# One decoder layer on 8 cores: first norm's roots between the w_in issues, w_out ahead of the sample's states, other slots in the first two stages

## The chip, the cores and the metric

The kernel runs on the 8 cores of one Trainium2 chip, one of the 8 prompt sequences and 16 of the 128 decode samples on each. The metric is the device time in microseconds of the slowest core. Lower is better.

## The reference, cut to what matters

```
xn = rmsnorm(x, g1);  xr, gr, q, k, v = split(xn @ w_in)          # 1024 -> 512 + 512 + 512 + 128 + 128
xc = causal_conv4(xr);  r, i = sigmoid(blockdiag(xc))
h_t = a_t * h_{t-1} + sqrt(1 - a_t^2) * (i * xc);  rec = h * gelu(gr)    # a = exp(-8 r softplus(-lambda))
att = window attention (self + 128 tokens, 8 heads, 2 kv heads, a sink per head)
h = x + concat(rmsnorm(rec), rmsnorm(att)) @ w_out
y = rmsnorm(h + w_down(silu(hn @ w_gate) * (hn @ w_up))),  hn = rmsnorm(h)
```

A prompt has 2048 tokens of width 1024, the hidden width is 2816. The same layer is computed for 16 samples of one token, with their own convolution and recurrence states and key/value caches.

## The kernel before, in words

A core treats its prompt as four tiles `u` of 512 tokens, each of four blocks `s` of 128. The program has stages `t` from -1 to 4. Stage -1 does everything of tile 0 up to its FFN; stage `t` runs the FFN of tile `t` (68 weight units, one a slot) beside the front part of tile `t + 1`. Five instruction streams are emitted: `pe`, `act`, `dve`, `pool`, `sp`. All five walk the same list, `timetable(t)`: a table (`PLACED`, `STAGE_AT`, `STARTS`) gives each step of each task a slot, steps are sorted by slot (inside a slot by the task's first slot), and each engine takes its own steps in this order. A slot is no time: it only sets the order on each engine, and semaphores do the rest.

The names that matter, in stage -1 (104 slots):

- `norm n1 0 s`: first norm of block `s`: square and sum on ACT (L1015), root on POOL (`power`, L1473 and L1476: a multiply-add and a `pow`), scaling on DVE into `XN` (L1223), eight transposes on PE (L686), copy with the gain into `XT1` on DVE (L1208). `norm n1 1 s` is the same for tile 1, `n2` the second norm, `sn` the sample's.
- `WIN`: w_in in 14 chunks, loaded and cast by 14 transfers that POOL issues ahead of its walk (L1568), with `BDA`, `BDX` and `MASK` among them. Chunks 0, 1, 10, 11 are the recurrence's input, 8, 9, 12, 13 its gate, 2 k, 3 v, 4 to 7 q. `chunk` (L696) is eight matmuls of 128x512. `warm` (L895) are two matmuls on chunk 0 with no use for the result.
- `rg 0 a`: recurrence for channel blocks `a`, `a + 1`: `xr` (PE), `ev` (ACT, L1046), `conv` (DVE, L1257), `xcb` (ACT, L1058), `r`, `i` (PE), `tr` (ACT, L1063), `ti` (ACT, L1068 to L1074), `ti2` (DVE, L1269), `beta` (ACT, L1078), `gx` (ACT, L1084), `u` (POOL, L1500), `hs` (DVE scan, L1275), `rec` (POOL, L1507). ACT loads a table (1.28 us) when it passes from tanh and exp to the square root of `beta`, to the gelu of `gx`, and back.
- `att 0 m`: half a block of attention: scores (PE, step 0), maxima (DVE L1300, step 1), exp (ACT L1095, step 2), the sink's exp (ACT L1101) and transposes (PE L774) in step 3, copy (DVE L1310, step 4), values (PE L782, step 5), division (DVE L1316 to L1325, step 6). `tail`: attention's norm (step 2 is DVE L1333, step 3 PE L791). `rstat`: the recurrence's norm.
- `woutc k`: w_out's chunk `k`, loaded by SP (`load_w`) into one of three staging buffers, is multiplied by the gain on DVE (L1230). Chunks 3 to 7 are loaded after chunk `k - 3` is scaled. `wout` step 0 (L802) and step 1 (L811): the output projection, its recurrent half first.
- `lead n`: load of the FFN's weight unit `n` by POOL (L1544, 256 KB after the cast, the shape of a w_in chunk). `xstg`: tile 1's rows by SP. `cache`: key and value caches.

SP waits for chunk 8 of w_in before it issues anything after the first tile's rows:

```
        sp.wait_ge(*after(f"l_win{WIN_ORDER[8]}"))
        e.dma_start(out=SMALL[:, 0:192], ...)     # the sample's convolution states
        e.dma_start(out=SMALL[:, 192:256], ...)   # and its recurrence state
        for n in range(3):
            load_w(n)
```

Of the kernel before, what the change touches and what calls it, by code (L numbers as in the profile page):

```python
# [176 lines left out]
WARM = (0, 10, 11, 13, 15, 2, 3, 4, 7, 8)  # L177

PLACED = {(-1, 'att', 0, 0): (26, 28, 30, 32, 34, 34, 34),
          (-1, 'att', 0, 1): (28, 30, 32, 34, 36, 38, 40),  # L180
          (-1, 'att', 0, 2): (39, 41, 43, 47, 49, 51, 53),
          (-1, 'att', 0, 3): (39, 41, 43, 47, 49, 51, 53),
          (-1, 'att', 0, 4): (48, 50, 52, 54, 64, 64, 66),
          (-1, 'att', 0, 5): (50, 54, 56, 58, 64, 68, 68),
          (-1, 'att', 0, 6): (60, 62, 64, 66, 68, 70, 72),
          (-1, 'att', 0, 7): (64, 66, 68, 70, 72, 74, 76),
          (-1, 'cache'): (80,),
          (-1, 'gains'): (74,),
          (-1, 'kv', 0): (20, 22, 24, 28, 30),
          (-1, 'kv', 1): (99, 103, 103, 103, 103),  # L190
          (-1, 'lead', 0): (91,),
          (-1, 'lead', 1): (74,),
          (-1, 'lead', 2): (54,),
          (-1, 'lead', 3): (66,),
          (-1, 'lead', 4): (70,),
          (-1, 'lead', 5): (65,),
          (-1, 'lead', 6): (78,),
          (-1, 'lead', 7): (91,),
          (-1, 'lead', 8): (92,),
# [32 lines left out]
          (-1, 'warm', 0): (26,),  # L232
          (-1, 'warm', 10): (3,),
          (-1, 'warm', 11): (1,),
          (-1, 'warm', 13): (1,),
          (-1, 'warm', 15): (12,),
          (-1, 'warm', 2): (7,),
          (-1, 'warm', 3): (3,),
          (-1, 'warm', 4): (10,),
          (-1, 'warm', 7): (8,),  # L240
          (-1, 'warm', 8): (3,),
          (-1, 'wout', 0, 0): (76, 78, 84),
          (-1, 'wout', 0, 1): (80, 80, 84),
# [10 lines left out]
          (-1, 'xstg', 1, 0): (24,),  # L254
          (-1, 'xstg', 1, 1): (8,),
          (-1, 'xstg', 1, 2): (18,),
          (-1, 'xstg', 1, 3): (15,),
# [15 lines left out]
          (0, 'att', 1, 1): (16, 18, 18, 19, 22, 23, 24),  # L273
          (0, 'att', 1, 2): (20, 20, 21, 22, 23, 24, 26),
          (0, 'att', 1, 3): (25, 25, 26, 27, 30, 31, 33),
          (0, 'att', 1, 4): (35, 36, 37, 38, 39, 39, 41),
          (0, 'att', 1, 5): (37, 38, 39, 40, 40, 41, 44),
          (0, 'att', 1, 6): (44, 45, 46, 47, 48, 50, 50),
          (0, 'att', 1, 7): (47, 48, 49, 52, 52, 53, 53),
# [146 lines left out]
def emit(nc, T, places):  # L426
# [1040 lines left out]
    def pool_program(e):  # L1467
# [98 lines left out]
        pool.wait_ge(*after("l_res1", 0))  # L1566
        for n, ch in enumerate(WIN_ORDER):
            e.dma_start(out=WIN[:, ch, :, :].rearrange("p k j -> p (k j)"), in_=win_d[ch]).then_inc(*landed(f"l_win{ch}"))  # L1568
            if n == 3:
                e.dma_start(out=BDA[:].rearrange("p c j -> p (c j)"), in_=bd_d[0].rearrange("p c j -> p (c j)")).then_inc(*landed("l_bda"))  # L1570
                e.dma_start(out=BDX[:].rearrange("p c j -> p (c j)"), in_=bd_d[1].rearrange("p c j -> p (c j)")).then_inc(*landed("l_bdx"))
            if n == 5:
                e.dma_start(out=MASK[:], in_=mask_d).then_inc(*landed("l_mask"))
# [5 lines left out]
    def sp_program(e):  # L1579
# [113 lines left out]
        sp.wait_ge(*after(f"l_win{WIN_ORDER[8]}"))  # L1693
        e.dma_start(out=SMALL[:, 0:192], in_=sct_d.rearrange("p j b -> p (j b)")).then_inc(*landed("l_sst"))
        e.dma_start(out=SMALL[:, 192:256], in_=h0t_d.rearrange("p c b -> p (c b)")).then_inc(*landed("l_sst"))
        for n in range(3):
            load_w(n)
        walk(e, {"woutc": woutc, "cache": cache, "gains": gains, "copies": copies, "smp": smp, "norm": norm, "xres": xres, "xstg": xstg, "kv": kv, "att": att, "wout": wout, "ffn": ffn})
# [126 lines left out]
```

## Time and profile before

| | |
|---|---|
| time, median of 3 runs | 772.19 us (771.18 to 772.98) |
| time of the profiled execution | 771.46 us |
| its span on the slowest core (core 2) | 769.9 us; the others 766.9 to 769.4 |
| PE busy | 720.1 us (94%) |
| DVE, ACT, POOL busy | 447.5, 342.0, 198.8 us |
| DMA moved | 127.75 MB, 166 GB/s |

The profile is of one execution, and times in its rows are microseconds from the span's start. The time of that execution is its span and 1.6 us around it. A row of the timeline gives start, busy time, engine, line, operation, output and inputs, count, and in brackets the idle time before it with what ended it.

### The profile page before, as it was taken

The numbers are of one execution on the slowest core, as the hardware profiler recorded it, in microseconds if no ns is written. First come the engines' busy times: TensorE is split into PE (matmuls) and PEld (weight loads), VectorE is DVE, ScalarE is ACT, GpSimd is POOL, SyncE is SP. The second block draws the span as 40 slices with busy tenths as digits, with TensorE's granted clock in tenths as the row PEclk, the third lists the DMA queues.
The fourth block names the chain that finished last, engine by engine and source line by source line (L and its number), as shares of the span: only waits on it lengthen the run. The fifth ranks groups of instructions, "written<-read, shape, count | busy, mean of one in ns | idle before, by whom it ended". The sixth has DMA issues, their size and how long they took to land.

```text
span 769.9 us, 14798 instructions; the slowest of 8 cores (766.9 to 769.9 us)
## 1 busy us (share of the span) xinstructions
PE 720.1 (94%) x4644; PEld 355.3 (46%) x4644; DVE 447.5 (58%) x886; ACT 342.0 (44%) x642; POOL 198.8 (26%) x383
## 2 busy tenths in 40 slices
PE   1886699999989999999999999999999999999995
PEld 0433455545444545444555555544444444444442
DVE  0658874576577564666477563486575655523335
ACT  3198843765554342483744441457732423100102
POOL 4213732252534242223162230113130012000001
PEclk9998999999999999999999999999999999999999
DMA  7972546879998986598678585378964666845542
GB/s 162 161 257 58 137 108 142 155 143 195 203 209 148 208 163 127 131 227 230 163 160 220 129 187 151 100 212 231 178 204 111 154 141 173 261 130 171 152 131 114
DMA packets 74027, 127.75 MB, mean 166 GB/s; under 512 B 20336, under 2 KB 23824, under 8 KB 73792
## 3 DMA queue, kind: packets, MB, share of 16 engines
q1 hardware_dynamic: 56816, 97.12, 42.8%
q0 software_dynamic: 17136, 29.70, 26.5%
q8 instruction: 39, 0.64, 0.3%
q14 instruction: 36, 0.29, 0.1%
HBM read 127.35 MB, written 28.12 MB: 202 GB/s over the span
## 4 chain that ended last, share of the span: by engine, by line
PE 82%; DVE 6%; issue 4%; ACT 4%; POOL 3%; DMA 1%; DVEq 0%; SPq 0%; POOLq 0%; ACTq 0%
PE FB L842 36%; PE FB L871 18%; PE MB L696 8%; PE MB L811 6%; PE FB L860 1%; PE MB L686 1%; PE FB L696 1%; PE MB L822 1%; PE MB L774 1%; DMA RES<-xp 1%; ACT P L1095 1%; POOL WIN L1568 1%; PE MB L768 1%; PE MB L710 1%; PE MB L782 1%
## 5 line engine op out<-in xcount | busy, mean ns | idle before, releaser
L842 PE MATMUL FB<-XT,WF 128*128 128x512 bf16 x1408 | 320.1, 379 | 0.5 <-DVE RES L1360 0.4
L842 PEld LDWEIGHTS FB<-XT,WF 128*128 128x128 bf16 x1408 | 134.5, 98 | 158.1 <-issue 5.3
L871 PE MATMUL FB<-WF,FFT 128*128 128x512 bf16 x660 | 152.5, 380 | 0.1
L1127 ACT ACTIVATE TH<-FB 128x512 f32<-128x512 f32 x88 | 52.6, 598 | 172.5 <-PE FB L842 171.9
L1351 DVE SCALAR_TENSOR_TENSOR TH<-TH,FB 128x512 f32<-128x512 f32 x88 | 60.3, 685 | 98.7 <-PE FB L842 91.8
L1544 POOL DMA_DIRECT2D WF<-w_ffn x102 | 58.4, 573 | 179.5 <-PE FB L842 54.5
L871 PEld LDWEIGHTS FB<-WF,FFT 128*128 128x128 bf16 x660 | 61.9, 98 | 71.9 <-issue 4.3
L696 PE MATMUL MB<-XT,WIN 128*128 128x512 bf16 x336 | 78.6, 379 | 0.0
L1473 POOL TENSOR_SCALAR SM<-SM 128x1 f32<-128x1 f32 (+1 forms) x68 | 17.7, 261 | 230.1 <-ACT JUNK L1015 212.6
L1360 DVE TENSOR_TENSOR RES<-FB,RES 128x512 f32<-128x512 f32 x64 | 42.4, 690 | 50.7 <-PE FB L871 46.1
L1353 DVE SCALAR_TENSOR_TENSOR FFT<-FB,TH 128x512 bf16<-128x512 f32 x88 | 60.9, 692 | 9.4
L1015 ACT ACTIVATE JUNK<-RES 128x1024 bf16<-128x1024 f32 x36 | 37.9, 1054 | 57.5 <-DVE RES L1360 28.4
L1095 ACT ACTIVATE P<-MB,SM 128x256 bf16<-128x256 f32 (+1 forms) x114 | 44.1, 470 | 23.2 <-DVE SM L1296 23.0
L1296 DVE CUSTOM_DVE_ANT_0 MB<-MB,MASK,NSINK 128x256 f32<-128x256 f32 x96 | 40.8, 486 | 15.2 <-PE MB L768 15.2
L696 PEld LDWEIGHTS MB<-XT,WIN 128*128 128x128 bf16 x336 | 32.0, 98 | 36.3 <-issue 0.2
L1476 POOL TENSOR_TENSOR SM<-SM,PW 128x1 f32<-128x1 f32 (+1 forms) x68 | 43.0, 633 | 10.1
L1342 DVE SCALAR_TENSOR_TENSOR RES<-MB,SM,RES 128x512 f32<-128x512 f32 x27 | 20.0, 748 | 23.9 <-PE MB L811 23.9
L1524 POOL TENSOR_TENSOR SM<-SM,COLS 128x4 f32<-128x4 f32 x32 | 10.3, 321 | 90.3 <-DVE SM L1296 69.2
L1266 DVE SCALAR_TENSOR_TENSOR XC<-XR,COLS,XC 128x512 f32<-128x512 f32 x36 | 27.1, 751 | 4.7 <-DVE XC L1266 0.9
L811 PE MATMUL MB<-WOUT,ATT 128*128 128x512 bf16 x108 | 27.8, 380 | 0.0
L1226 DVE SCALAR_TENSOR_TENSOR XN<-RES,SM,GB 128x1024 bf16<-128x1024 f32 x16 | 20.5, 1281 | 10.7 <-PE MB L686 5.9
L811 PE MATMUL MB<-WOUT,REC 128*128 128x512 bf16 x96 | 24.6, 379 | 0.0
(278 smaller groups left out, 838.2 us busy)
## 6 DMA issues: line engine op xcount, KB each, us to landing
WF<-wf_scr SPq DMA_DIRECT2D x162, 256.0 KB, 3.1
WF<-w_ffn POOLq DMA_DIRECT2D x94, 256.0 KB, 6.0
wf_scr<-WF SPq DMA_DIRECT2D x64, 256.0 KB, 6.8
RES<-xp SPq DMA_DIRECT2D x16, 512.0 KB, 7.5
y_p<-RES SPq DMA_DIRECT2D x16, 512.0 KB, 6.6
XSTG<-xp SPq DMA_DIRECT2D x9, 512.0 KB, 6.7
RES<-w_out SPq DMA_DIRECT2D x8, 512.0 KB, 6.3
WIN<-w_in POOLq DMA_DIRECT2D x14, 256.0 KB, 14.6
```

Of the source, the lines that this page charges most:

```text
L696: ins = e.matmul(ps[:, :], WIN[:, ch, c, :], XT1[key[1] % 2][:, c, :], start=(c == 0), stop=(c == 7))
L811: ins = e.matmul(ps[:, :], x, WOUT[:, c, dh * 512:(dh + 1) * 512], start=(c == 0), stop=(c == 7))
L842: ins = e.matmul(FB[ib][:, :], w, XT2[:, c, :], start=(c == 0), stop=(c == 7))
L871: ins = e.matmul(FB[s][:, :], FFT[:, fl * 512 + s * 128:fl * 512 + (s + 1) * 128], w, start=(fl == 0), stop=(fl == HF - 1))
L1095: e.activation(P[m % 2][:, hc * 256 + no_prev(u, m // 2):(hc + 1) * 256], MB.of(("sc", u, m, hc // 2))[:, (hc % 2) * 256 + no_prev(u, m // ...
L1127: e.activation(TH[:, f % 2, :], FB[2 * fl % 4][:, :], AF.Tanh, scale=0.5).then_inc(*done("th", t, f))
L1296: e.tensor_tensor_reduce(sc, sc, MASK[:, :], scale=-1.0, scalar=NSINK[:, 4 * cp + hc:4 * cp + hc + 1], op0=ALU.add, op1=ALU.min, accum_out ...
L1351: e.scalar_tensor_tensor(TH[:, f % 2, :], TH[:, f % 2, :], 1.0, FB[(2 * fl + 1) % 4][:, :], ALU.add, ALU.mult).then_inc(*done("thu", t, f))
L1353: e.scalar_tensor_tensor(FFT[:, fl * 512:(fl + 1) * 512], FB[2 * fl % 4][:, :], 0.5, TH[:, f % 2, :], ALU.mult, ALU.mult).then_inc(*done(" ...
L1360: e.tensor_tensor(x, FB[s][:, :], x, ALU.add).then_inc(*done("add", t, h, dh, s))
L1476: e.tensor_tensor(dst, src, col if n == 1 else col.broadcast_to([src.shape[0], n]), ALU.pow).then_inc(*done(names[1], *key))
L1544: e.dma_start(out=WF[:, n % NW, 0:width(n)], in_=wf_d[n % UNITS, :, 0:width(n)]).then_inc(*landed(*unit_landed(n)))
```

## The change

POOL no longer issues the 14 chunks in one run ahead of its walk. Each is a step `wload` with a slot, in the order 4, 0, 2, gates, 5, mask, 1, 6, 3, 7, 8, 10, 12, 9, 13, 11. The roots of blocks 0, 1 and 2, and 3 stand between them: after chunk 4, after the gates, and after chunk 6; the sample's root stands ahead of chunk 11. SP's w_out loads 0 to 2 (`rest`, still after chunk 8) come ahead of the sample's states (`states`, slot 32). Four of the `lead` loads (5, 4, 2, 3) move from slots 54 to 70 to slots 22 to 28, right behind chunk 11 in POOL's stream. `WARM` has 8 members instead of 10. On DVE, `woutc 0` and `woutc 1` both stand behind `att.1(0,0)` and ahead of `ti2_a` and `att.1(0,1)`; before, `woutc 0` was ahead of `att.1(0,0)` and `woutc 1` behind `ti2_b`. On ACT the second `beta` and `gx` follow the sink's exp of `att 0 5`; before, that exp stood between them. On PE `wout.0(0,0)` moves ahead of `att.5(0,7)` and `tail.3(0,0)`. In stage 0 the sample's steps 4 to 7 move to slots 0 to 4, `tail 1 1` moves from slots 42 to 45 to slots 37 to 40, and others move by a few slots.

```diff
-WIN_ORDER = (0, 1, 2, 4, 5, 3, 6, 7, 8, 9, 10, 11, 12, 13)
+GATES, BAND = 14, 15
+LOADS = (0, 1, 2, 4, GATES, 5, 3, BAND, 6, 7, 8, 9, 10, 11, 12, 13)
...
-WARM = (0, 10, 11, 13, 15, 2, 3, 4, 7, 8)
+WARM = (0, 13, 14, 15, 2, 3, 4, 7)
...
-          (-1, 'lead', 2): (54,),
-          (-1, 'lead', 3): (66,),
-          (-1, 'lead', 4): (70,),
-          (-1, 'lead', 5): (65,),
+          (-1, 'lead', 2): (28,),
+          (-1, 'lead', 3): (28,),
+          (-1, 'lead', 4): (27,),
+          (-1, 'lead', 5): (22,),
...
-          (-1, 'norm', 'n1', 0, 0): (0, 2, 4, 6, 6),
-          (-1, 'norm', 'n1', 0, 1): (2, 2, 4, 7, 9),
-          (-1, 'norm', 'n1', 0, 2): (5, 6, 8, 10, 12),
-          (-1, 'norm', 'n1', 0, 3): (5, 6, 8, 10, 12),
+          (-1, 'norm', 'n1', 0, 0): (0, 0, 0, 0, 1),
+          (-1, 'norm', 'n1', 0, 1): (2, 2, 2, 5, 7),
+          (-1, 'norm', 'n1', 0, 2): (2, 2, 2, 5, 8),
+          (-1, 'norm', 'n1', 0, 3): (3, 8, 8, 10, 15),
...
-          (-1, 'woutc', 0): (24,),
-          (-1, 'woutc', 1): (33,),
+          (-1, 'woutc', 0): (28,),
+          (-1, 'woutc', 1): (28,),
...
+        for n, ch in enumerate(LOADS):
+            task(n // 4, 1, "wload", ch)
+        task(4, 1, "rest")
+        task(12, 1, "states")
...
+        def wload(_, ch):
+            pool.wait_ge(*after("l_res1", 0))
+            if ch < GATES:
+                e.dma_start(out=WIN[:, ch, :, :].rearrange("p k j -> p (k j)"), in_=win_d[ch]).then_inc(*landed(f"l_win{ch}"))
...
+        def rest(_):
+            sp.wait_ge(*after(f"l_win{LOADS[10]}"))
+            for n in range(3):
+                load_w(n)
+
+        def states(_):
+            e.dma_start(out=SMALL[:, 0:192], in_=sct_d.rearrange("p j b -> p (j b)")).then_inc(*landed("l_sst"))
+            e.dma_start(out=SMALL[:, 192:256], in_=h0t_d.rearrange("p c b -> p (c b)")).then_inc(*landed("l_sst"))
```

## Rows read from the trace of the kernel before

**Rows 1.** The page's first line.
```profile
span 769.9 us, 14798 instructions; the slowest of 8 cores (766.9 to 769.9 us)
```

**Rows 2.** Busy time by stretch: engines (instructions), PE clock, DMA share, GB/s.
```profile
40.00:93.00 53.00, 38.01 (x354) 19.38 (x352) 41.07 (x88) 48.26 (x97) 21.36 (x33) 0.94 0.51 153
...
93.00:123.06 30.06, 29.80 (x201) 16.24 (x202) 19.50 (x27) 13.98 (x24) 11.43 (x24) 0.94 0.58 126
...
66.00:70.00 4.00, 3.57 (x25) 1.29 (x23) 3.47 (x11) 3.91 (x8) 1.24 (x4) 0.50 0.00 0
...
93.00:97.00 4.00, 3.75 (x15) 1.62 (x16) 2.48 (x6) 2.61 (x6) 3.31 (x8) 0.62 0.54 68
...
207.00:249.00 42.00, 39.92 (x252) 18.59 (x251) 29.67 (x77) 18.34 (x39) 19.25 (x37) 1.00 0.95 181
```

**Rows 3.** Timeline of PE: first matmuls, first output projection, first FFN unit.
```profile
17.30 3.57 PE L895 MATMUL MB<-WIN 128*128 128x512 bf16 x8 [17.30 <-DMA WIN<-w_in]
...
29.30 3.61 PE L696 MATMUL FB<-XT,WIN 128*128 128x512 bf16 x16 [1.82 <-DVE XT L1208]
...
93.03 0.38 PE L791 MATMUL FB<-IDB,O 128*128 128x128 bf16 x4 [0.86 <-DVE O L1333]
...
122.90 1.89 PE L842 MATMUL FB<-XT,WF 128*128 128x512 bf16 x8
```

**Rows 4.** Timeline of POOL: w_in's first issues, then the first and last root.
```profile
10.67 2.38 POOL L1568 DMA_DIRECT2D WIN<-w_in  x4 [8.84 <-DMA RES<-xp]
...
19.97 0.19 POOL L1473 TENSOR_SCALAR SM<-SM 128x1 f32<-128x1 f32 x1
20.31 0.56 POOL L1476 TENSOR_TENSOR SM<-SM,PW 128x1 f32<-128x1 f32 x1
...
23.83 1.00 POOL L1476 TENSOR_TENSOR SM<-SM,PW 128x1 f32<-128x1 f32 x1
```

**Rows 5.** Issue to landing: w_in's 14 chunks, w_out's first and second.
```profile
DMA to landing us min/median/max: 6.5/14.6/21.4
...
RES<-w_out SPq DMA_DIRECT2D x1, 512.0 KB, 8.3
...
RES<-w_out SPq DMA_DIRECT2D x1, 512.0 KB, 9.5
```

**Rows 6.** Timeline of SP: what it issues after chunk 8 of w_in.
```profile
33.39 0.35 SPq L1694 DMA_DIRECT2D RES<-sct  x1
...
34.55 1.60 SPq L1584 DMA_DIRECT2D RES<-w_out  x3
```

**Rows 7.** Queues at 33.3-36 and 41-44 us; landing of the weight load issued at 97.3.
```profile
q0 software_dynamic: 265, 0.48, 112.8%
...
q1 hardware_dynamic: 268, 0.98, 102.0%
...
WF<-w_ffn POOLq DMA_DIRECT2D x1, 256.0 KB, 10.4
```

**Rows 8.** Timeline of DVE in stage -1.
```profile
42.95 0.76 DVE L1230 TENSOR_SCALAR WOUT<-RES,COLS 128x1024 bf16<-128x1024 f32 x1 [4.00 <-DMA RES<-w_out]
...
63.27 2.46 DVE L1257 SCALAR_TENSOR_TENSOR XR<-FB,COLS,XR 128x511 f32<-128x511 f32 x3 [0.73 <-ACT XR L1046]
...
80.12 1.27 DVE L1275 TENSOR_TENSOR_SCAN XT<-GB,HCAR,XT 128x512 f32<-128x512 f32 x1
...
92.34 0.55 DVE L1333 TENSOR_SCALAR O<-O,SM 128x512 bf16<-128x512 f32 x1 [0.72 <-POOL SM L1517]
```

**Rows 9.** Timeline of ACT in stage -1.
```profile
46.76 1.14 ACT L1095 ACTIVATE P<-MB,SM 128x128 bf16<-128x128 f32 x4
...
50.08 0.60 ACT L1095 ACTIVATE P<-MB,SM 128x128 bf16<-128x128 f32 x2
...
65.81 0.62 ACT L1058 CAST XCB<-XR 128x512 bf16<-128x512 f32 x1 [1.94 <-DVE XR L1257]
...
77.62 1.28 ACT L1101 ACT_TABLE_LOAD   x1
```

More of the change, by code:

```diff
@@ new lines @@
+PLACED = {(-1, 'att', 0, 0): (27, 28, 31, 32, 34, 34, 34),
+          (-1, 'att', 0, 1): (29, 30, 36, 36, 36, 38, 40),
+          (-1, 'att', 0, 2): (31, 41, 43, 46, 49, 52, 53),
+          (-1, 'att', 0, 3): (36, 41, 43, 46, 49, 55, 55),
+          (-1, 'att', 0, 4): (42, 50, 55, 56, 64, 64, 66),
+          (-1, 'att', 0, 5): (45, 50, 56, 56, 64, 66, 68),
+          (-1, 'att', 0, 6): (60, 62, 64, 67, 67, 68, 72),
+          (-1, 'att', 0, 7): (64, 66, 68, 69, 72, 74, 76),
+          (-1, 'cache'): (80,),
+          (-1, 'gains'): (70,),
+          (-1, 'kv', 0): (24, 26, 26, 26, 34),
+          (-1, 'kv', 1): (103, 103, 103, 103, 103),
+          (-1, 'lead', 0): (84,),
+          (-1, 'lead', 1): (64,),
+          (-1, 'lead', 2): (28,),
+          (-1, 'lead', 3): (28,),
+          (-1, 'lead', 4): (27,),
+          (-1, 'lead', 5): (22,),
+          (-1, 'lead', 6): (78,),
+          (-1, 'lead', 7): (83,),
+          (-1, 'lead', 8): (84,),
[15 rows of a table added]
@@ L215 @@
           (-1, 'q', 0, 2): (24, 26),
[3 rows of a table removed]
[3 rows of a table added]
           (-1, 'q', 1, 2): (95, 103),
           (-1, 'q', 1, 3): (99, 103),
[2 rows of a table removed]
-          (-1, 'rstat', 0): (68, 70, 72),
+          (-1, 'rest'): (8,),
+          (-1, 'rg', 0, 0): (16, 18, 20, 20, 20, 27, 20, 22, 22, 23, 23, 25, 25, 27, 26, 29, 29, 31, 30, 33, 31, 33, 39, 40, 41, 40, 43, 46, 45, 54),
+          (-1, 'rg', 0, 2): (40, 42, 42, 44, 44, 46, 44, 46, 46, 51, 48, 49, 49, 51, 52, 53, 53, 55, 53, 57, 55, 54, 57, 59, 61, 63, 63, 65, 65, 67),
+          (-1, 'rstat', 0): (67, 70, 70),
@@ L226 @@
           (-1, 'smp', 2): (70,),
-          (-1, 'smp', 3): (78,),
-          (-1, 'tail', 0, 0): (69, 69, 73, 75, 75),
+          (-1, 'smp', 3): (74,),
+          (-1, 'states'): (32,),
+          (-1, 'tail', 0, 0): (66, 69, 73, 74, 77),
           (-1, 'tail', 0, 1): (72, 74, 76, 78, 80),
@@ L231 @@
           (-1, 'tail', 0, 3): (76, 78, 80, 82, 84),
[L232 to L243, printed above, removed]
+          (-1, 'warm', 0): (16,),
+          (-1, 'warm', 13): (9,),
+          (-1, 'warm', 14): (9,),
+          (-1, 'warm', 15): (30,),
+          (-1, 'warm', 2): (5,),
+          (-1, 'warm', 3): (11,),
+          (-1, 'warm', 4): (12,),
+          (-1, 'warm', 7): (11,),
+          (-1, 'wload', 0): (2,),
+          (-1, 'wload', 1): (6,),
+          (-1, 'wload', 10): (8,),
+          (-1, 'wload', 11): (21,),
+          (-1, 'wload', 12): (8,),
+          (-1, 'wload', 13): (12,),
+          (-1, 'wload', 14): (2,),
+          (-1, 'wload', 15): (5,),
+          (-1, 'wload', 2): (2,),
+          (-1, 'wload', 3): (8,),
+          (-1, 'wload', 4): (0,),
+          (-1, 'wload', 5): (5,),
+          (-1, 'wload', 6): (7,),
+          (-1, 'wload', 7): (8,),
+          (-1, 'wload', 8): (8,),
+          (-1, 'wload', 9): (10,),
+          (-1, 'wout', 0, 0): (73, 78, 84),
+          (-1, 'wout', 0, 1): (76, 80, 84),
           (-1, 'wout', 0, 2): (84, 84, 88),
-          (-1, 'wout', 0, 3): (86, 86, 88),
-          (-1, 'woutc', 0): (24,),
-          (-1, 'woutc', 1): (33,),
-          (-1, 'woutc', 2): (53,),
+          (-1, 'wout', 0, 3): (84, 86, 88),
+          (-1, 'woutc', 0): (28,),
+          (-1, 'woutc', 1): (28,),
+          (-1, 'woutc', 2): (48,),
           (-1, 'woutc', 3): (54,),
@@ L253 @@
           (-1, 'woutc', 7): (76,),
[L254 to L257, printed above, removed]
+          (-1, 'xstg', 1, 0): (20,),
+          (-1, 'xstg', 1, 1): (21,),
+          (-1, 'xstg', 1, 2): (14,),
+          (-1, 'xstg', 1, 3): (21,),
           (0, 'adds', 0, 0, 0, 0): (28,),
@@ L272 @@
           (0, 'att', 1, 0): (10, 11, 13, 14, 15, 15, 17),
[L273 to L279, printed above, removed]
[1 row of a table removed]
+          (0, 'att', 1, 1): (16, 18, 19, 19, 22, 23, 25),
+          (0, 'att', 1, 2): (20, 20, 20, 22, 23, 24, 26),
+          (0, 'att', 1, 3): (25, 25, 31, 31, 31, 32, 34),
+          (0, 'att', 1, 4): (35, 36, 37, 38, 39, 41, 41),
+          (0, 'att', 1, 5): (37, 38, 39, 40, 40, 42, 44),
+          (0, 'att', 1, 6): (44, 45, 47, 47, 48, 50, 52),
+          (0, 'att', 1, 7): (47, 48, 49, 52, 53, 53, 53),
[1 row of a table added]
           (0, 'norm', 'n1', 2, 1): (43, 44, 45, 49, 51),
[1 row of a table removed]
[1 row of a table added]
           (0, 'norm', 'n1', 2, 3): (57, 60, 61, 65, 67),
[1 row of a table removed]
[1 row of a table added]
           (0, 'norm', 'n2', 1, 1): (56, 56, 57, 59, 60),
           (0, 'norm', 'n2', 1, 2): (57, 57, 59, 59, 60),
[4 rows of a table removed]
-          (0, 'rstat', 1): (34, 36, 37),
-          (0, 'smp', 10): (12,),
[4 rows of a table added]
+          (0, 'rstat', 1): (34, 35, 37),
+          (0, 'smp', 10): (13,),
           (0, 'smp', 11): (13,),
           (0, 'smp', 12): (19,),
-          (0, 'smp', 13): (20,),
-          (0, 'smp', 14): (14,),
+          (0, 'smp', 13): (21,),
+          (0, 'smp', 14): (13,),
           (0, 'smp', 15): (21,),
@@ L318 @@
           (0, 'tail', 1, 0): (36, 37, 38, 39, 40),
-          (0, 'tail', 1, 1): (42, 43, 44, 45, 45),
+          (0, 'tail', 1, 1): (37, 38, 39, 40, 40),
           (0, 'tail', 1, 2): (44, 45, 48, 49, 51),
-          (0, 'tail', 1, 3): (55, 56, 57, 58, 60),
+          (0, 'tail', 1, 3): (55, 56, 57, 58, 59),
           (0, 'wout', 1, 0): (42, 42, 43),
@@ L324 @@
           (0, 'wout', 1, 2): (51, 51, 54),
-          (0, 'wout', 1, 3): (62, 62, 63),
+          (0, 'wout', 1, 3): (62, 62, 66),
           (0, 'xres', 1, 0): (26,),
-          (0, 'xres', 1, 1): (30,),
+          (0, 'xres', 1, 1): (42,),
           (0, 'xres', 1, 2): (23,),
@@ L891, in warm @@
         def warm(_, n):
-            pe.wait_ge(*after(f"l_win{WIN_ORDER[0]}"))
+            pe.wait_ge(*after(f"l_win{LOADS[0]}"))
             ps = take(("warm", n), "warm", n)
             for _ in range(2):
-                ins = e.matmul(ps[:, :], WIN[:, WIN_ORDER[0], 0, :], WIN[:, WIN_ORDER[0], 0:4, :], start=True, stop=True)
+                ins = e.matmul(ps[:, :], WIN[:, LOADS[0], 0, :], WIN[:, LOADS[0], 0:4, :], start=True, stop=True)
             ins.then_inc(*done("warm", n))
@@ L1544, in load @@
             e.dma_start(out=WF[:, n % NW, 0:width(n)], in_=wf_d[n % UNITS, :, 0:width(n)]).then_inc(*landed(*unit_landed(n)))
+        def wload(_, ch):
+            pool.wait_ge(*after("l_res1", 0))
+            if ch < GATES:
+                e.dma_start(out=WIN[:, ch, :, :].rearrange("p k j -> p (k j)"), in_=win_d[ch]).then_inc(*landed(f"l_win{ch}"))
+            if ch == GATES:
+                e.dma_start(out=BDA[:].rearrange("p c j -> p (c j)"), in_=bd_d[0].rearrange("p c j -> p (c j)")).then_inc(*landed("l_bda"))
+                e.dma_start(out=BDX[:].rearrange("p c j -> p (c j)"), in_=bd_d[1].rearrange("p c j -> p (c j)")).then_inc(*landed("l_bdx"))
+            if ch == BAND:
+                e.dma_start(out=MASK[:], in_=mask_d).then_inc(*landed("l_mask"))
         def lead(k, n):
@@ L1565, in pool_program @@
         e.memset(VTOK[:, :, :, 64:65], 1.0).then_inc(*done("kvinit"))
[L1566 to L1573, printed above, removed]
         pool.wait_ge(*after("pw", 1))
-        walk(e, {"norm": norm, "rg": rg, "rstat": rstat, "att": att, "tail": tail, "smp": smp, "lead": lead, "ffn": ffn})
+        walk(e, {"wload": wload, "norm": norm, "rg": rg, "rstat": rstat, "att": att, "tail": tail, "smp": smp, "lead": lead, "ffn": ffn})
     def sp_program(e):
@@ L1692, in sp_program @@
         e.dma_start(out=XSMP[:, :], in_=xs_d).then_inc(*landed("l_xsmp"))
[L1693 to L1698, printed above, removed]
+        walk(e, {"rest": rest, "states": states, "woutc": woutc, "cache": cache, "gains": gains, "copies": copies, "smp": smp, "norm": norm, "xres": xres, "xstg": xstg, "kv": kv, "att": att, "wout": wout, "ffn": ffn})
         for s in range(4):
```

31 lines of the change are left out of this document (8 added, 23 removed), and 44 rows, old and new, of the table PLACED.

## The prediction

> **What bounds the kernel now.** I read the windows by stage first, then the timelines of the engines up to 125 us. The span is 769.9 us [rows 1], the execution took 771.46 us, so 1.56 us lie around the span; the median of the three runs is 0.73 us above this execution. The reader is to see two regimes. From 93 us on PE is full: 29.80 of 30.06 us up to 123, and in stage 0 only the stretch 207 to 249 shows a loss, 2.08 us [rows 2]. Whatever PE is asked to do after 93 us is paid in full, and what is saved ahead of 93 us is saved at the end. From 40 to 93 us PE has 38.01 of 53 us, ACT 48.26 and DVE 41.07 [rows 2]: there ACT and DVE pass the work to each other, and PE waits. Before that, PE's first projection starts at 29.30 us behind the last `XT1` copy, though w_in's first chunk was there at 17.30 [rows 3]. So three dates matter: 29.30, the first `tail.3` at 93.03 (from where PE is dense), and the first FFN unit at 122.90 [rows 3].
>
> **Step 1, the roots.** POOL's first issue is at 10.67, behind the wait for the second block, which stays. Four issues take 2.38 us, 0.55 us each after a first of 0.8 [rows 4]. The first root starts at 19.97 and takes 0.19, a gap, and 0.56, so 0.9 us; the last, whose `pow` took 1.00 us, ends at 24.83 [rows 4]. After the change nine issues and four roots lie between 10.67 and the end of the last root: 9 x 0.55 + 0.25 = 5.2 us and 4 x 0.9 to 1.3 = 3.6 to 5.2 us, so it ends at 19.5 to 21.1, 4 to 5 us earlier. In the trace of before the first projection starts 4.5 us behind the last root (29.30 less 24.83), because two copies queue; the last block then comes alone (scaling 0.75, transposes 0.6, copy 1.2), 2.9 us with gaps. `XT1` is whole at about 23.3 and PE's first projection starts at about 24.2, after the warm matmuls that stand ahead of it: **5.1 us earlier**. It isn't cut short by w_in: its transfers land 6.5 us after the first issue and up to 21.4 us after the last [rows 5], because a backlog is served one by one: 17.2 for the first, 33.3 for the ninth, when SP's wait ended [rows 6], so 1.74 us a chunk with the gates and the mask counted by size (16.1 us for 9.25), and 1.64 up to the last at 40.6. A POOL issue that comes 1 to 4 us later still finds the backlog 5 us and more deep. Chunk 1 (fifth chunk, gates and mask ahead) lands at about 26.2 and is wanted at 27.7; the slack is smallest there.
>
> **Step 2, up to the first exp.** Eight projections of 1.73 us (a 16-matmul group of 3.61 is two, overlapping [rows 3]), a wait of about 1 us for `xcb`, and `r`, `i`: the first scores end at 40.6, 4 us earlier than before. ACT has by then a table load, two `tr`, two `ti`, four q copies; `att.2(0,0)` starts at about 43.2 against 46.76 [rows 9].
>
> **Step 3, the wait that I expect in its place.** The second exp, `att.2(0,1)`, needs `att.1(0,1)` on DVE, and now `woutc 0` and `woutc 1` stand ahead of it. Before, `woutc 0` already waited 4.00 us for its load and started at 42.95, harmlessly; the first load was issued at 34.55 [rows 8, 6] and landed 8.3 us later, the second 9.5 us after its issue, at 44.6 [rows 5]. Why so late: from 33.3 to 36 us the software queue (POOL's transfers) had 265 packets and 112.8% of the engines, and the hardware queue (SP's) has no row, though SP had issued at 33.39 [rows 7, 6]. The hardware queue gets all engines from 41 us, when w_in is through. In the other direction the weight load issued at 97.3, just behind 1.5 MB of SP's, took 10.4 us [rows 7]. So what is issued first is served first. The four `lead` loads are now issued at about 24.5 to 27 us, ahead of w_out's at 33.4, and are of w_in's shape: 4 x 1.64 to 1.74 = 6.6 to 7.0 us. The states (128 KB in short rows) no longer stand ahead, which gives back about 1.1 us. `woutc 1` lands at 44.6 + 6.8 - 1.1 = 50.3, is scaled by 51.1, then come `ti2_a` 0.69 and `att.1(0,1)` 0.95: `att.2(0,1)` starts at about 52.9, against 50.08 [rows 9]. ACT stands idle from 44.3; **the 5.1 us of step 1 are gone and 2.8 us are owed**. Behind the DVE wait also stand `ti2_b` and the first copies for PE, so PE idles about 8 us.
>
> The Trainium skill ("DMA: Bandwidth & Descriptors", section on queues, rings and completion order) says that each DMA engine takes turns between the queues that have work. By that rule w_out would have had half of the engines from 33.4 us and there would be no wait at all; the row of 33.3 to 36 us disagrees, and its outcome is among the rivals.
>
> **Step 4, to the second pair's convolution.** ACT's order from `att.2(0,1)` to `ev_b` is unchanged and it has no idle time there: `conv_b` starts at 63.27 + 2.8 = 66.1 [rows 8].
>
> **Step 5, to the second scan (80.12).** ACT wins the 1.94 us at `xcb_b`, which `tr_a` now fills, and one table load of 1.28 us, as the sink's exp no longer stands between `beta` and `gx` [rows 9]; ACT is back at about +0.4. DVE has the same work as before in that stretch, of 16.85 us [rows 8], with about 1.2 us of gaps to lose: the scan comes at 81.7, **+1.6**.
>
> **Step 6, to the first `tail.3` (93.03).** Before, DVE waited 0.72 us for POOL's `rstat` at 92.34 [rows 8]; with `tail.0` and the gram earlier it does not. DVE's own work from the scan is about 11.5 us: `tail.2` at 93.2, PE's `tail.3` at about 94.2, **+1.2**.
>
> **Step 7, what PE has left.** `wout.0(0,0)` (8 matmuls, 1.73 us) and one group of transposes (0.45) were done ahead of it in idle time: **-2.2**. Before, PE ran at a granted clock of 0.62 from 93 to 97 us, and of 0.50, the 1.2 GHz level, from 66 to 70 [rows 2], each time after gaps in its work; full speed would have saved 1.9 us on the matmuls of the first. The low level will come again after the gaps of step 3, which ACT and DVE cover; whether it comes at 93 is open (0 to 1.9), and I take **-0.8**. Then nothing up to the first FFN unit: the fill (tile 1's projections) is as before, and the last second norm has about 8.3 us from its `wout`, of which it needs 7.5.
>
> **Step 8, stage 0.** 2.08 us of idle time [rows 2] can be won, as `tail 1 1` comes 5 slots earlier; an equal new stall can appear, as the tile's last `n2` comes one slot later: -2.1 to +1.7, I take **-0.7**. The sample's steps 4 to 7 fall where PE is full and wait for nothing that is late. Two `warm` fewer lie in idle time: 0; so do the later stages, whose tables stay.
>
> **Sum:** +1.2 - 2.2 - 0.8 - 0.7 = -2.5 us, so 769.0 us against this execution, and 769.6 against the median (0.6 above, as with the runs shown). Bounds of this case: landing of `woutc 1` 1 us either way, clock 0 to -1.9, stage 0 -2.1 to +1.7: 766 to 772.5.
>
> **Rivals.**
> - *The DVE wait is carried to the end* (slower). If DVE sets the pace all along, what ACT wins in step 5 is off the path, and the projection moved in step 7 meets rec or w_out late: 772.19 + 2.8 = 775.0. For it: DVE 41.07 of 53 us, with real waits few. Against: 2.2 us of PE work do leave the dense part. It decides if steps 5 and 7 give under 1.3 us together, or if the second w_out load lands after 52.
> - *The queues share*, so no DVE wait: the hardware queue alone moves 0.98 MB in 3 us [rows 7], so two w_out loads take 3.2 us, 6.4 at half rate, and with 2 us to start and land they are there at 42; `att.2(0,1)` starts at 47.0, 3.1 us earlier than before instead of 2.8 later, and everything behind it follows by 5.9 us: 763.7. Against: [rows 7], both directions.
> - *Gains and losses cancel*: the landing at 51.3, the clock low again at 93, nothing in stage 0: 769.6 + 1.0 + 0.8 + 0.7 = 772.1. For it: each is as likely as not.
> - *The roots bring nothing forward*, as chunk 1 or chunk 5 lands late: by up to 3 us this costs nothing more, since step 3 swallows the early start anyway; it is the forecast again.
>
> **How the numbers follow.** Forecast 0.52, shared queues 0.12, cancelled 0.18, carried 0.18. A measurement of this kernel can tell 0.2%, 1.5 us, from no change. The forecast's own range has some 0.05 within this: faster 0.59, within 0.2% 0.23, slower 0.18. The range leaves a tenth out at each side: below, most of the shared case; above, the worse half of the carried case: 764.5 to 774.5.
>
> **What would show it.** Right: first L696 at about 24 us; the longest DVE wait of stage -1 at L1230 for `w_out`, ending near 50 us; the second exp near 53; one ACT table load fewer; PE idle from 46 to 54; first FFN unit at 120 to 121.5. Wrong: w_out landing by 45 us (shared queues), a first FFN unit later than 123, or a PE loss in stage 0 above 2.1 us.

## The result and the profile after

In runs that alternate with the kernel before, the changed kernel takes 0.9959 of its time, 95% interval 0.9943 to 0.9975: about 769.0 us, 3.2 us less. A second set of such runs gave 0.9954 (0.9942 to 0.9966). Cores of a die that ran at a lower clock are left out of all comparisons, which leaves cores 4 to 7 and no ratio for the first set of experiments below. The profiled execution took 768.30 us. The forecast was 769.6, in a range of 764.5 to 774.5, with 0.59 for faster. So the size and the sign came true; the way there did not: step 3 failed, steps 4 and 7 were in part wrong, and two errors of opposite sign cancelled.

The page's first line of the changed kernel:

```profile
span 766.8 us, 14697 instructions; the slowest of 8 cores (762.8 to 766.8 us)
```

Its windows follow (same columns as in [rows 2]; two stretches end at its own dates, 91.83 for the first `tail.3`, 119.86 shortly behind the first FFN unit's start).

```profile
0.00:40.00 40.00, 21.05 (x132) 11.49 (x135) 14.88 (x23) 14.91 (x26) 18.25 (x43) 1.00 0.88 163
40.00:91.83 51.83, 39.17 (x345) 21.01 (x347) 41.86 (x88) 44.15 (x93) 20.29 (x31) 0.90 0.60 167
91.83:119.86 28.03, 26.91 (x201) 15.18 (x201) 19.47 (x27) 13.68 (x24) 10.94 (x22) 1.00 0.62 143
60.00:64.00 4.00, 3.25 (x23) 2.00 (x23) 2.48 (x4) 3.50 (x11) 1.41 (x2) 0.61 0.20 69
93.00:97.00 4.00, 3.04 (x23) 1.52 (x22) 3.42 (x6) 1.78 (x4) 3.24 (x7) 1.00 0.00 0
```

Before, the first 40 us were:

```profile
0.00:40.00 40.00, 19.39 (x124) 9.79 (x125) 14.21 (x23) 10.26 (x19) 14.92 (x39) 1.00 0.93 165
```

From 40 us to the first `tail.3` ACT is busy for 4.1 us less than in [rows 2], but it has no less to do: 4.65 us more of its work are done ahead of 40 us. PE's low clock now falls at 60 to 64 us (0.61), where ACT and DVE set the pace, and no longer at 93 to 97, where it was 0.62.

PE's dates on its timeline (start, length): the first projection, the output projection that was hoisted, the first `tail.3`, the first FFN unit.

```profile
25.22 1.89 PE L717 MATMUL MB<-XT,WIN 128*128 128x512 bf16 x7
...
90.08 1.67 PE L823 MATMUL FB<-WOUT,REC 128*128 128x512 bf16 x7
91.59 0.41 PE L803 MATMUL MB<-VTOK,PTS 128*128 128x65 bf16 x8
91.83 0.39 PE L812 MATMUL MB<-IDB,O 128*128 128x128 bf16 x4
...
119.71 1.25 PE L863 MATMUL FB<-XT,WF 128*128 128x512 bf16 x5
```

Against [rows 3] the first projection is 4.1 us earlier, the first `tail.3` 1.2 us and the first FFN unit 3.2 us: the early start shrinks and grows again. One core of one execution can be 1 us off, so the table has the medians over the eight cores, each core's date read from its own timeline, in two profiled executions of the changed kernel.

| date (us) | before | changed | changed, second set |
|---|---|---|---|
| first projection | 28.12 | 23.55 | 23.62 |
| second scan | 79.02 | 77.67 | 77.08 |
| first `tail.3` | 91.92 | 91.66 | 92.06 |
| first FFN unit | 121.70 | 119.19 | 119.27 |
| next stage's first unit | 297.36 | 294.33 | 294.39 |

POOL's timeline in the changed kernel, with its roots between the issues:

```profile
10.88 0.77 POOL L1570 DMA_DIRECT2D WIN<-w_in  x1 [9.05 <-DMA RES<-xp]
11.73 0.19 POOL L1494 TENSOR_SCALAR SM<-SM 128x1 f32<-128x1 f32 x1
...
20.43 0.56 POOL L1497 TENSOR_TENSOR SM<-SM,PW 128x1 f32<-128x1 f32 x1
...
27.16 2.13 POOL L1565 DMA_DIRECT2D WF<-w_ffn  x4
```

SP's, at w_out's loads:

```profile
33.38 1.47 SPq L1607 DMA_DIRECT2D RES<-w_out  x3
```

Then the queues (packets, MB, share of the 16 engines), q0 for POOL's transfers and q1 for SP's: the first row is all there is from 33 to 36 us, the next pair 36 to 41, then 41 to 44, then 44 to 48, with the landing of w_out's and of tile 1's rows:

```profile
q0 software_dynamic: 282, 0.51, 106.4%
...
q0 software_dynamic: 300, 0.55, 75.4%
q1 hardware_dynamic: 146, 0.55, 30.6%
...
q0 software_dynamic: 132, 0.24, 50.5%
q1 hardware_dynamic: 133, 0.49, 50.0%
...
q0 software_dynamic: 182, 0.33, 50.5%
q1 hardware_dynamic: 181, 0.65, 49.7%
...
RES<-w_out SPq DMA_DIRECT2D x3, 512.0 KB, 12.1
...
XSTG<-xp SPq DMA_DIRECT2D x1, 512.0 KB, 20.1
```

This is neither of the two orders that I had weighed. For the first 3 to 4 us the hardware queue gets nothing, as in [rows 7]. From then on the two queues move the same number of packets: 132 and 133, 182 and 181. Four `lead` loads stand in the software queue, and w_out doesn't wait for them to end.

DVE's timeline around the wait of step 3 (idle time before, and what ended it, in brackets):

```profile
44.01 0.75 DVE L1251 TENSOR_SCALAR WOUT<-RES,COLS 128x1024 bf16<-128x1024 f32 x1
45.92 0.75 DVE L1251 TENSOR_SCALAR WOUT<-RES,COLS 128x1024 bf16<-128x1024 f32 x1 [1.16 <-DMA RES<-w_out]
```

ACT's timeline beside it:

```profile
45.42 1.12 ACT L1116 ACTIVATE P<-FB,SM 128x128 bf16<-128x128 f32 x4
...
48.30 1.14 ACT L1116 ACTIVATE P<-MB,SM 128x128 bf16<-128x128 f32 x4 [1.66 <-DVE SM L1323]
...
55.85 1.06 ACT L1036 ACTIVATE JUNK<-XSTG 128x1024 bf16<-128x1024 f32 x1 [1.27 <-DMA XSTG<-xp]
```

The wait is there, but it ends at 45.92 and not near 50, and the second exp starts at 48.30, not 52.9. Before it was 50.08 [rows 9]. ACT's last row is a second wait that the forecast didn't have: the rows of tile 1 come late too. And PE, which the forecast had idle from 46 to 54 us, is busy for 6.20 of these 8 us.

### The profile page after: what moved, and what is told of

Read it like the earlier page. It is cut to its first block, busy times and chain, and to the rows that moved or that the text cites. A ratio compares the mean times of both kernels' runs of the same rounds, so it can differ in the third digit from the quotient of the medians.

```text
span 766.8 us, 14697 instructions; the slowest of 8 cores (762.8 to 766.8 us)
## 1 busy us (share of the span) xinstructions
PE 713.1 (93%) x4557; PEld 357.0 (47%) x4640; DVE 449.2 (59%) x886; ACT 340.1 (44%) x640; POOL 201.3 (26%) x383
## 3 DMA queue, kind: packets, MB, share of 16 engines
HBM read 127.35 MB, written 28.12 MB: 203 GB/s over the span
## 4 chain that ended last, share of the span: by engine, by line
PE 74%; DMA 8%; issue 6%; DVE 6%; ACT 3%; POOL 2%; SPq 0%; DVEq 0%; POOLq 0%; ACTq 0%
PE FB L863 34%; PE FB L892 16%; PE MB L717 7%; PE MB L832 6%; DMA XSTG<-xp 4%; DMA PTS<-P 2%; DMA WIN<-w_in 1%; PE FB L881 1%; PE MB L843 1%; PE MB L707 1%; DMA RES<-xp 1%; ACT P L1116 1%; PE MB L795 1%; PE MB L803 1%; DVE XC L1287 1%
## 5 line engine op out<-in xcount | busy, mean ns | idle before, releaser
L863 PE MATMUL FB<-XT,WF 128*128 128x512 bf16 x1366 | 315.0, 379 | 3.2 <-issue 0.8
L892 PE MATMUL FB<-WF,FFT 128*128 128x512 bf16 x640 | 148.9, 379 | 1.1
L717 PE MATMUL MB<-XT,WIN 128*128 128x512 bf16 x337 | 81.2, 385 | 0.8 <-ACT GX L1105 0.5
L1116 ACT ACTIVATE P<-MB,SM 128x256 bf16<-128x256 f32 (+1 forms) x110 | 43.0, 473 | 27.2 <-DVE SM L1317 25.4
L707 PE MATMUL MB<-IDB,XN 128*128 128x128 bf16 (+1 forms) x208 | 16.4, 225 | 16.4 <-DVE XN L1244 16.4
L832 PE MATMUL MB<-WOUT,ATT 128*128 128x512 bf16 x101 | 26.2, 379 | 0.2
```

Source lines behind the costliest of these rows:

```text
L717: ins = e.matmul(ps[:, :], WIN[:, ch, c, :], XT1[key[1] % 2][:, c, :], start=(c == 0), stop=(c == 7))
L832: ins = e.matmul(ps[:, :], x, WOUT[:, c, dh * 512:(dh + 1) * 512], start=(c == 0), stop=(c == 7))
L863: ins = e.matmul(FB[ib][:, :], w, XT2[:, c, :], start=(c == 0), stop=(c == 7))
L892: ins = e.matmul(FB[s][:, :], FFT[:, fl * 512 + s * 128:fl * 512 + (s + 1) * 128], w, start=(fl == 0), stop=(fl == HF - 1))
L1116: e.activation(P[m % 2][:, hc * 256 + no_prev(u, m // 2):(hc + 1) * 256], MB.of(("sc", u, m, hc // 2))[:, (hc % 2) * 256 + no_prev(u, m // ...
```

## Experiments

There are twelve runs in three sets, each set beside the kernel before; `changed_again` and `leads_late_again` repeat a kernel. The number given is the mean of the core spans over the executions of a kernel, less that of before in the same set (768.55, 768.3 and 768.5 us). In the first set the spans and medians are those of cores 4 to 7. The changed kernel itself stands at -4.1 (second set).

### First set

**leads_late**: tile 1's four early `lead` loads back in the slots of before.

```
-          (-1, 'lead', 2): (28,),
-          (-1, 'lead', 3): (28,),
-          (-1, 'lead', 4): (27,),
-          (-1, 'lead', 5): (22,),
+          (-1, 'lead', 2): (54,),
+          (-1, 'lead', 3): (66,),
+          (-1, 'lead', 4): (70,),
+          (-1, 'lead', 5): (65,),
```

> The changed kernel with its four early FFN weight loads back in the slots of the kernel before (54 to 70). Theory A (queues take turns once SP's transfers flow, and the four loads hold up w_out and tile 1's rows): the DVE wait for w_out's second load (0.5 to 2.7 us by core in the changed kernel) and ACT's wait for tile 1's rows (0.5 to 1.6 us) vanish, the second recurrence scan comes 1 to 1.5 us earlier than 77.7 (median of the cores), and the time falls by about 1 us. Theory B (what is issued first is served first, step 3 of the prediction): w_out's second load lands 6 us earlier, and the time falls by 4 to 6 us. Theory C (ACT and DVE set the pace, the waits lie in their slack): no change within 0.4 us.

-5.9 us. None of the four cores waits for w_out or for tile 1's rows; the first FFN unit is at 116.1. The early loads seem to cost something, 1.8 us against the changed kernel of another set; the third set has this kernel again.

**roots_behind**: all of w_in's issues ahead of the roots, the chunks in the order of the changed kernel; the other steps of the first norm as changed.

```
-LOADS = (0, 1, 2, 4, GATES, 5, 3, BAND, 6, 7, 8, 9, 10, 11, 12, 13)
+LOADS = (4, 0, 2, GATES, 5, BAND, 1, 6, 3, 7, 8, 10, 12, 9, 13, 11)
...
-          (-1, 'wload', 0): (2,),
+          (-1, 'wload', 0): (0,),
... (15 such pairs of lines)
```

> The changed kernel with all w_in issues, in the same order, ahead of the roots of the first norm, all else as changed. Theory A (the early start is worth only part of its 4.6 us, since the DVE and ACT waits for transfers take the rest): first projection back at 28, the waits for w_out and for tile 1's rows gone, time up by 1.5 to 3 us. Theory B (the early start is swallowed whole by the DVE wait, step 3 of the prediction): no change within 0.5 us. Theory C (the early start is what the change gains): up by 3.5 us or more, the time of the kernel before or above.

+2.0 us, first projection at 32.1 where before has 28.0. That is no clean undo: the norm's other steps, moved together, now queue behind late roots. It says how much a wrong place costs, not what the right one brings; `roots_late` below is the clean one.

**wout_back**: `wout.0(0,0)` back from slot 73 to 75.

> The changed kernel with the first half of the first output projection (8 matmuls, 1.73 us) back behind the first transposes of attention's tail, as before. Theory A (step 7: it was done in idle time of PE): the first of these transposes 1.2 us earlier, the first FFN unit 1 to 1.7 us later, time up by 1 to 1.7 us. Theory B (the transposes wait for it, so it only changed places): no change within 0.3 us.

-3.9 us: the same as changed. On PE's timeline of core 6 the projection now stands behind `tail.3`:

```profile
88.64 0.41 PE L803 MATMUL FB<-VTOK,PTS 128*128 128x65 bf16 x8
88.88 0.39 PE L812 MATMUL FB<-IDB,O 128*128 128x128 bf16 x4
89.39 1.89 PE L823 MATMUL MB<-WOUT,REC 128*128 128x512 bf16 x8
```

The stretch from `tail.3` to the first FFN unit is 28.6 us there (medians of cores 4 to 7), 27.2 in the changed kernel, 29.8 before. What the hoist saves in that stretch it adds directly ahead of it: the stretch from the second scan to `tail.3` is 12.5 us here, against 13.8 and 14.6 in the changed kernel's two executions and 12.9 before (medians of the same cores). L823 at 90.08 in the changed kernel's timeline shows how: it ends where L803 and `tail.3` start.

**stage0_back**: all of stage 0's slots as before.

> The changed kernel with the whole of stage 0's table as before; stage -1 as changed. Theory A (stage 0 lost 1.35 us less on most cores): stage 0 from first FFN unit to the next stage's takes 175.7 us again instead of 174.3, time up by 1.3 us. Theory B (the difference belongs to stage -1's end): no change within 0.4 us.

-2.1 us, and stage 0 takes 177.9 us against 175.0 and 175.8 in the changed kernel's two executions and 176.0 before (same cores). In its own set it is 1.8 us slower than `wout_back`. Behind the new stage -1 the old table no longer fits. PE's longest waits in it, on core 5 (total, times, longest):

```profile
PE MB L812 <- DVE XT L1229: 2.2, 1, 2.2
PE MB L789 <- ACT P L1116: 0.5, 1, 0.5
```

### Second set

**changed_again**: the changed kernel.

> The changed kernel as it is, beside the others of this series. All theories: 3 to 3.5 us below the kernel before; first projection at 23 to 25.6 by core, first FFN unit near 119, stage 0 174 to 175 us on most cores.

0.9954 (0.9942 to 0.9966), -4.1 us.

**roots_only**: the kernel before, with only w_in's issues and the first norm's steps as changed, and five `warm` steps two to four slots later. The sample's states stay ahead of w_out, the loads late, `woutc 0` ahead of the first maxima.

> The slots of the kernel before in both stages, with its late weight loads and the states ahead of w_out; only the w_in issues and the first norm's roots and copies stand as in the changed kernel. Theory A (the early start passes as far as transfers let it; here DVE must scale w_out's first chunk, which lands near 41, ahead of the first maxima, so only 1 to 2 of the 4.6 us get through): first projection near 23.5, DVE waits 6 us or more for w_out's first load, first FFN unit and time 1 to 2 us earlier than before. Theory B (ACT and DVE fill all up to 93 us, so the start passes nearly whole): 3.5 us or more below before. Theory C (nothing passes): no change within 0.4 us.

1.0010 (1.000 to 1.002), +0.3 us: nothing, though the first projection starts at 24.9 instead of 28.1 (medians). DVE's timeline on core 0 shows where it goes:

```profile
42.69 0.75 DVE L1253 TENSOR_SCALAR WOUT<-RES,COLS 128x1024 bf16<-128x1024 f32 x1 [8.42 <-DMA RES<-w_out]
```

The load doesn't come earlier with the start, but 2.0 us later than before: `woutc 0` starts at 42.8 against 40.8 in the medians. DVE waits 5.6 to 8.7 us for it over the cores, against 1.5 to 4.0 before, and the first maxima stand behind it. The second exp is still 1.0 us early (47.9 against 48.9), and by the second scan (79.12 against 79.02) that is gone too.

**roots_late**: the changed kernel with w_in's issues, in its own order of chunks, ahead of the roots and the first norm in the slots of before.

> The changed kernel with all w_in issues ahead of the roots, and the first norm's steps of tile 0 in the slots of the kernel before, so that its scalings and copies queue as they did there; the earlier trial of this kind had kept the changed order and started its first projection only at 32. Theory A: first projection near 28.5, waits for w_out gone, time 2.5 to 4 us above the changed kernel, so near the kernel before: the early start is most of the gain. Theory B (the other edits carry the gain, step 3 of the prediction): within 1 us of the changed kernel.

0.9991 (0.9978 to 1.0004), -1.2 us: 2.9 us of the 4.1 are the roots'.

**table_back**: `att.3(0,5)` in slot 58 again, so that ACT has its extra table load.

> The changed kernel with the sink's exp and the transposes of attention's sixth half block back between the second square root and gelu of stage -1: one ACT table load of 1.28 us more, near 76 us. Theory A (ACT sets the pace there): the time rises by about 1.3 us. Theory B (step 5 of the prediction: DVE sets it, ACT's 1.28 us lie in its slack): no change within 0.5 us.

0.9952 (0.9934 to 0.9969), -4.6 us: the table load costs nothing.

### Third set

**leads_late_again**: as `leads_late`.

> The changed kernel with one edit: four of tile 1's lead loads (2 to 5) back in the later slots of before. All else, the early roots and the new slots, is as changed. It is the earlier run of the same kernel once more, to have the whole chip's time. Theory A (the early loads share the DMA engines half and half with w_out's loads and with tile 1's rows, and hold both up): the mean core span is 762 (before 768.3, changed 764.2), ratio to before 0.992, no DVE wait of over 0.3 us at a w_out load, the second exp near 46, the first FFN unit 2 to 3 us ahead of the changed kernel's 119.2. Theory B (the loads cost nothing; what was seen was one half of one chip): 764 to 765, ratio 0.9955, the first FFN unit at 119.

0.9945 (0.9932 to 0.9958), -5.1 us, between the two expectations. DVE waits 0.2 to 0.7 us for w_out on three cores, ACT for tile 1's rows on none; the first FFN unit is at 117.6. Both sets put it below the changed kernel, by 1.8 and 1.0 us, but its ratio's interval overlaps that of `changed_again`, which ran in another set, and one profiled execution differs from the next by as much. It is the fastest of all, and not proved faster than the changed one.

**scaled_later**: `woutc 0` and `1` behind `att.1(0,1)`, the loads early.

```
-          (-1, 'woutc', 0): (28,),
-          (-1, 'woutc', 1): (28,),
+          (-1, 'woutc', 0): (31,),
+          (-1, 'woutc', 1): (31,),
```

> The changed kernel with woutc 0 and 1 (the two first scalings of w_out) in slot 31 on DVE, behind att.1(0,1), in place of slot 28 ahead of it; the early lead loads stay. So a late w_out load can no longer hold up the second exp. Theory A (what the early loads cost is this wait of DVE, 0.5 to 2.7 us): the second exp starts at 46 to 46.7 against 48.3, and 1.5 to 2.4 us are won to the end: 762 to 762.7. Theory B (the cost lies in tile 1's rows, which come late for ACT, and in the transfers behind them): the second exp comes earlier, ACT's wait for the rows is longer by as much, and the mean span stays at 764 to 764.5. In between, the split is read from the first tail.3 (91.7 in the changed kernel, 88.9 with the loads late).

0.9961 (0.9948 to 0.9974), -3.7 us. ACT on core 7:

```profile
43.48 1.12 ACT L1116 ACTIVATE P<-FB,SM 128x128 bf16<-128x128 f32 x4
44.48 0.21 ACT L1122 ACTIVATE SM<-SM 128x4 f32<-128x4 f32 x1
44.57 1.15 ACT L1116 ACTIVATE P<-MB,SM 128x128 bf16<-128x128 f32 x4
...
55.41 1.06 ACT L1036 ACTIVATE JUNK<-XSTG 128x1024 bf16<-128x1024 f32 x1 [4.55 <-DMA XSTG<-xp]
```

The wait of step 3 is gone, the second exp starts at 44.57, and nothing is won: ACT stands 4.55 us in front of tile 1's rows instead, 1.4 to 4.6 us over the cores. What DVE's wait takes would otherwise be spent on the next one, the landing of tile 1's rows.

**states_first**: SP issues the sample's states ahead of w_out, as before, and the step `states` is left empty.

```
+            e.dma_start(out=SMALL[:, 0:192], in_=sct_d...)
+            e.dma_start(out=SMALL[:, 192:256], in_=h0t_d...)
             for n in range(3):
                 load_w(n)
```

> The changed kernel with SP's three first w_out loads behind the two transfers of the sample's states again, as before. Theory A (the states' 128 KB in short rows cost the w_out loads about as much as before, 1.1 us of the engines and up to 2 at half rate): the second w_out load lands 1 to 2 us later, the second exp at 49.5 to 50, and 0.5 to 1.5 us are lost to the end: 764.7 to 765.7. Theory B (the states go unnoticed): 764 to 764.5, the second exp at 48.3.

0.9994 (0.9984 to 1.0004), -0.7 us: 3.4 us of the 4.1 are gone, more than either theory had. DVE's timeline on core 0:

```profile
44.15 0.75 DVE L1251 TENSOR_SCALAR WOUT<-RES,COLS 128x1024 bf16<-128x1024 f32 x1 [2.96 <-DMA RES<-w_out]
46.84 0.75 DVE L1251 TENSOR_SCALAR WOUT<-RES,COLS 128x1024 bf16<-128x1024 f32 x1 [1.94 <-DMA RES<-w_out]
```

ACT's:

```profile
49.23 1.14 ACT L1116 ACTIVATE P<-MB,SM 128x128 bf16<-128x128 f32 x4 [5.45 <-DVE SM L1323]
```

The second exp is at 51.2 in the median of the cores, against 47.9 and 47.2 in the changed kernel. The queues of this core from 37 to 40 us, then SP's alone from 35 to 39:

```profile
q0 software_dynamic: 220, 0.40, 89.7%
q1 hardware_dynamic: 220, 0.16, 22.7%
...
q1 hardware_dynamic: 235, 0.12, 15.2%
```

220 packets against 220, but 0.16 MB against 0.40. The turns go by packet, and the states' short rows use them up: 235 packets and 4 us for 0.12 MB, about what the two transfers have. In the changed kernel 131 hardware packets carry 0.49 MB from 38 to 41 us, beside 140 software packets. From SP's first issue to the start of `woutc 1` it is 15.2 to 16.3 us here and 11.7 to 12.8 on the cores of the changed kernel that wait for the load (medians 15.8 and 12.1). That is 3.6 us, the size of what is lost. The second scan is at 80.7, against 77.1.

**slots_only**: `roots_late` with the loads late as well; w_in's own chunks stay in the changed kernel's order here too.

> Only the change of slots: the roots and the w_in issues in the order of before, the four lead loads late, the rest (w_out ahead of the states, woutc behind att.1(0,0), the sink's exp after gx, stage 0's table) as changed. It completes a square of four: early roots yes or no, early loads yes or no. Theory A (the two effects add up: roots 2.9 us, loads 2.4 us): mean span 764.7, ratio to before 0.9953. Theory B (each covers the other: with late roots the loads cost nothing, as w_out is there by the time it is wanted): 767, as with the early loads and the late roots (767.1), and the first FFN unit at 121.2.

0.9991 (0.9979 to 1.0002), -1.4 us. It completes a square:

| us against before | loads early | loads late |
|---|---|---|
| roots early | -4.1 | -5.1 (-5.9 in the first set) |
| roots late | -1.2 | -1.4 |

With late roots the loads cost nothing, as w_out is there when it is wanted: no core waits for it.

## Why the prediction was right, and where it was wrong

**Step 1 held.** First projection 25.22 (24.2 predicted), 4.5 us earlier in the medians (5.1). No projection waits for a chunk of w_in.

**Step 2** was 1.2 us too hopeful beyond that: the first exp comes 20.2 us behind the first projection, not 19.

**Step 3 failed, and it is the large one.** Its sentence "what is issued first is served first" gave a landing of w_out's second load at 50.3 and the second exp at 52.9; measured were 45.9 and 48.3, 4.6 us earlier. I had read [rows 7] as a row for the whole backlog. It is one for the first 3.5 to 4.5 us after SP's issue (w_out issued at 33.38, its first packets in the microsecond from 37). After that the queues take turns packet by packet. The Trainium skill ("DMA: Bandwidth & Descriptors", section on queues, rings and completion order) says that each DMA engine goes round between the queues with work, one packet at a time; from 41 to 44 us the packet counts agree (132 and 133). I had set that rule aside for a row that shows only its late start. Why the first packets come so late stays open. The rival of shared queues was wrong too: it had no such first stretch, put the wait at nothing and the end at 763.7; DVE does wait 1.16 us on this core, 0 to 2.7 over the cores, though on three of them the load is there before 45 us, the sign that the forecast had named for this rival.

**Step 4 left out a wait.** It gave ACT "no idle time" from the second exp on; ACT waits 1.27 us for tile 1's rows, and `conv_b` starts 14.6 us behind the second exp (62.91 on DVE's timeline) instead of 13.2.

**The cost of the states was mis-sized with it.** "About 1.1 us given back" is 3.4 us in the changed kernel, as `states_first` shows. Where w_out's loads share the engines by packet, what stands ahead of them in their own queue counts by packets, not by bytes. Before, the software queue ran empty while the states passed: from 38 to 39 us it had 52 packets and SP's queue 94, and in `roots_only` (core 0), which has no early `lead` loads either, 66 and 121; `states_first` (core 0), with those loads, has 80 and 80.

**"5.1 us gone, 2.8 owed" became 1.4 to 1.9 us won** at the second scan in the medians (step 5 had +1.6). The later dates of steps 5 and 6 follow from step 3. What step 5 says of ACT's table load, that it is off the path, held (`table_back`).

**Step 7 was half wrong.** The stretch from `tail.3` to the FFN shrank by 2.3 to 2.6 us, near the 3.0 forecast. But the projection wasn't done "in idle time": it holds up `tail.3` by about what it saves (`wout_back`: no cost). What is left of the step is 29.8 to 28.6 us with the projection back behind `tail.3`, 1.2 us for the 0.45 of transposes and for the clock, whose low stretch at 93 us did go. Its -2.2 should have been about -0.4.

**Step 8 came out near** its -0.7: stage 0 took 174.3 and 175.0 us in the medians, against 175.7. The loss it named at 207 to 249 us was partly won (1.1 us are left of 2.1 in the same stretch, 204 to 246 there); others took its place. PE's longest waits in the changed stage 0, on the profiled core:

```profile
PE MB L832 <- ACT P L1116: 2.0, 1, 2.0
PE MB L803 <- ACT PTS L1129: 0.8, 1, 0.8
```

**Why the sum still came near.** Step 3 was too dark by 3 to 3.5 us at the second scan, and the stretch from there to `tail.3` grew from 12.9 us to 14.0 and 15.0, where -0.4 was forecast. The hoisted projection explains that growth: with it back, `wout_back` has 12.5, as forecast. Two errors of opposite sign left 769.6 against 769.0, and that is luck. The medians win 3.0 us up to the next stage's first unit, the spans 4.1 on average; where the last 1 us comes from stays open.

**What each part is worth,** by undoing it alone: w_out ahead of the states 3.4 us, the early roots 2.9, stage 0's table about 2 (across sets), the hoisted projection and the table load 0, the early loads -1.0 to -1.8 (not proved to differ from 0). These don't add up to 4.1, because the parts need each other: the early roots alone, in the old slots, are worth nothing (`roots_only`), and early roots without an early w_out leave 0.7 (`states_first`). That `woutc 0` behind the first maxima matters too is read from DVE's wait in `roots_only`; no run undoes it alone.

## What to carry to other kernels

An early start is worth what the next transfer allows: before moving work forward, ask for each load behind it whether it also moves. When two queues are full at once, count packets on both sides, not bytes: a small transfer in short rows ahead of a wanted load cost 3.4 us here, three times what I had put it at. And removing a wait that the trace shows (`scaled_later`: 1.2 us of DVE) proves nothing until the next wait behind it is named.

## What the runs showed of the hardware

- Behind a software backlog the hardware queue's first packets come late: with w_out issued at 33.38 none are seen before 37 us on core 6, and from 33 to 36 us the software queue has 106.4% alone. With the states issued first at 31.41 (`states_first`, core 0) the first come in the microsecond from 35. In half-microsecond windows the first packet falls 3.5 to 4.5 us after SP's first issue on each of the eight cores in the kernel before, the changed kernel (both executions), `leads_late_again`, `roots_late`, `slots_only`, `roots_only` and `states_first`. So the four early loads in the backlog don't lengthen the delay. It is no fixed cost of the queue: over the whole profiled execution of the changed kernel, SP's 256 KB loads `WF<-wf_scr` land 3.1 us after their issue (median of 162). Its cause stays open.
- From then on the packets are even as long as the software queue has a backlog (132 to 133, 182 to 181, 220 to 220; in one stretch 140 to 131), whether those of the hardware queue carry 3.7 KB (0.49 MB in 131) or 0.7 KB on average (0.16 MB in 220). The software queue's packets have 1.9 KB (0.26 MB in 140) after the cast from float32 to bfloat16, so they read as much as a hardware packet of 3.7 KB. It is the row with the states that tells packets from bytes. When the backlog ends, the hardware queue gets more: 94 to 52 from 38 to 39 us in the kernel before (core 2).
